# Activations loaded feature-major and used before their norm is known, in the first stage of a two-block kernel

## The chip, the cores and the metric

The kernel runs on one core of a Trainium2 chip. The metric is the device time of one execution in microseconds (us), median of three runs. TensorE multiplies, VectorE and ScalarE prepare its operands, GpSimd does little here, and SyncE issues nearly all loads.

## The reference

There are 256 tokens of 1024 features (`x`) and 256 memory rows (`mem`). Only the first step of the first block matters here:

```python
h = rmsnorm(x, g_mix)                      # x * rsqrt(mean(x*x) + 1e-6) * g_mix
proj = h @ w_in                            # 1024 x (1732 + 3*1024) columns
q_s, k_s, v_s, q_d, k_d, v_d, q_i, k_i, w_i, q_m, gate_logits = split(proj)
# q_s, k_s, q_d, k_d, q_i, k_i go through rope; q_m does not
m = rmsnorm(mem, g_mem)
mem_k, mem_v = split(m @ w_mem_kv)
o_mem = attention(q_m, mem_k, mem_v)       # beside a sliding-window and a top-k attention
gates = sigmoid(gate_logits + b_gate)
```

Behind it come the three gated branches, an MLP and the whole second block; nothing of those is edited. The factor 1/rms belongs to a row (a token). It can therefore be applied to the rows of `x`, or to the rows of a product `x*g @ w`.

## The kernel before, in words

**Weights.** All weights stream through a ring of three slots, in "units" of 1 MB (2048 f32 per partition). For precision each unit is split in two: ScalarE rounds it to `hi` (fp32r), VectorE subtracts to get the rest, `lo`. The same is done to the activations (`hT_hi`, `hT_lo` for `x`; `two` for the memory). A product is three passes: hi x hi, hi x lo, lo x hi. So each unit costs ScalarE one rounding (`round_unit`) and VectorE one low part (`low_unit`), and TensorE waits for them (`have`, semaphores `hi_ready` and `split_ready`).

**Units of the first stage.** ("proj", 0) to ("proj", 5) are pairs: 512 columns of `w_in`, four of the eight k tiles per unit, tokens as output rows, 24 products of 128x512 a unit. ("proj", 6) holds the last 196 columns of `proj`, among them most of q_m. Then two units of `w_mem_kv`, and 12 gate units. Each engine's list of work is written out by hand in program order; semaphores join the lists.

**Activations.** `x` and `mem` are loaded row by row. VectorE or ScalarE takes the mean square of a row, ScalarE the root (`sd`), VectorE scales the row by 1/rms and by the gain, TensorE turns it in 128x128 tiles into PSUM, ScalarE rounds it to hi and VectorE makes lo. `g_mix` is spread over the partitions by a product with ones (`spread_gain`), `g_mem` by a broadcast load. Small vectors (gate bias, two of the second block) are loaded as rows and turned by TensorE.

**Behind the projections.** VectorE applies rope in three parts (640, 320 and 320 columns) and writes `roped`; TensorE turns this (13 tiles x 2, the semaphore `roped_ready`) between the two halves of gate unit 0, `gate(0, 0)` and `gate(0, 1)`. Then the attentions are woven with the other gate units.

Of the kernel before, what the change touches and what calls it, by code (L numbers as in the profile page):

```python
# [21 lines left out]
F32 = mybir.dt.float32  # L22
# [3 lines left out]
ACT = mybir.ActivationFunctionType  # L26
# [14 lines left out]
GAIN_ROW = 96  # L41
WARM_START = 4
WARM_FIRST = 1
# [10 lines left out]
N_PROJ = -(-C_GATE // UC)  # L54
WIDE_PROJ = N_PROJ - 1
# [4 lines left out]
T_QS, T_KS, T_QD, T_KD, T_QI, T_KI, T_QM, N_TURN = 0, 4, 5, 7, 8, 10, 11, 13  # L60
# [18 lines left out]
V_B1, V_PE, N_COLV = KT * N_VEC, KT * N_VEC + 4, KT * N_VEC + 4 + 32  # L79
# [56 lines left out]
def plan_tiles():  # L136
# [29 lines left out]
    names += norm(0) + [("p", g, b) for g in range(2) for b in range(NB)]  # L166
    names += half_norm(1, 0) + [("p", 2, 0)] + half_norm(1, 1) + [("p", 2, 1), ("vec",)]
    names += [("p", 3, b) for b in range(NB)]
# [32 lines left out]
    for seq, name in enumerate(names):  # L201
# [13 lines left out]
        elif name[0:3] == ("n", 1, 1):  # L215
            bank = 6 + name[3]
# [8 lines left out]
        elif name[0] == "vec":  # L225
            bank = 5
# [62 lines left out]
def by_token(name):  # L289

    if name[0] in ("w1", "w3"):
        return name[1] in TOK and name[2] == 0
    return name[0] in ("proj", "sv") or name in (("mu", 0), ("mu", 1), ("kv", KV_ORDER[0]), ("kv", KV_ORDER[1]))
# [21 lines left out]
def width(name):  # L315

    return KT * (3 * NH if name == ("qg", 0) else UC)
# [27 lines left out]
def rounded_rows(n, b, h):  # L345

    at = 4 * n + 2 * b + h
    return at if at else 1


def rows_made(n, b, h):

    at = sum(3 if m in SHARED else 4 for m in range(n)) + 2 * b + h + 1
    return at - (n in SHARED and b)
# [10 lines left out]


# [26 lines left out]
def two_blocks(nc, t, out):  # L393
    ctx = ExitStack()
    with ctx:  # L395
# [47 lines left out]
        one_row = sb("one_row", [P, P])  # L443
# [11 lines left out]
        rstd = sb("rstd", [P, NB])  # L455
        row_max = sb("row_max", [P, PROBS, 8])
# [50 lines left out]
        qkT = take(at, N_TURN, S)  # L507
# [8 lines left out]
        def gate_tile(i):  # L516
# [48 lines left out]
        first_in, first_hi, first_lo = ([sem(f"first_{what}{u}") for u in range(2)] for what in ("in", "hi", "lo"))  # L565
        g_mix_in, g_mix_ready, g_mem_in = sem("g_mix_in"), sem("g_mix_ready"), sem("g_mem_in")
        g_mix_zeroed, ident_made = sem("g_mix_zeroed"), sem("ident_made")
        turned_by_dve = sem("turned_by_dve")
        tile_done = sem("tile_done")
        tile_read = [sem(f"tile_read{i}") for i in range(8)]  # L570
        x_in = [[sem("x_in00"), sem("x_in01")], [sem("x_in1")]]
        mem_in, ident_in, const_in, vec_in, rel_in, sink_ld, pos_in = (
            sem(n) for n in ("mem_in", "ident_in", "const_in", "vec_in", "rel_in", "sink_ld", "pos_in"))
# [164 lines left out]
        def _(sp):  # L738
            for h in range(2):
                sp.dma_start(resid[:, 0, h * 512:(h + 1) * 512], t["x"][0, 0:P, h * 512:(h + 1) * 512]  # L740
                             ).then_inc(x_in[0][h], 16)

# [130 lines left out]
            for i in range(5, N_PROJ):  # L873
                load(("proj", i))
# [2579 lines left out]
```

## Time and profile before

| what | value |
|---|---|
| time, median of three runs | 1348.73 us (1348.46 to 1349.33) |
| profiled execution, span from first to last instruction | 1347.0 us |
| TensorE busy, share of the span | 1336.4 us, 99% |
| VectorE busy | 1043.8 us, 77% |
| ScalarE busy | 657.3 us, 49% |
| DMA, mean rate over the span | 199 GB/s |

The profile has no second time for the profiled execution itself. The span is what its engines show; the measured median is 1.7 us longer, and that holds what lies before the first and behind the last instruction.

### The profile page before, as it was taken

How to read it: one execution, taken by the hardware profiler on the slowest of the kernel's cores; microseconds unless marked ns; L12 is line 12 of the kernel's file. 1: busy time of each engine (PE TensorE's matmuls, PEld its weight loads, DVE VectorE, ACT ScalarE, POOL GpSimd, SP SyncE). 2: the span in 40 equal slices, each digit the busy share in tenths (PEclk: the TensorE clock that was granted, in tenths of full speed). 3: DMA queues.
4: the chain of work that ended last, by engine and by line, in shares of the span. 5: the costliest groups of instructions: out<-in, count | busy, mean ns of one | idle time of the engine just before them, and what ended most of it. 6: DMA issues, size and time to landing. Idle time of an engine off the chain costs nothing.

```text
span 1347.0 us, 21379 instructions
## 1 busy us (share of the span) xinstructions
PE 1336.4 (99%) x8305; PEld 1199.3 (89%) x8305; DVE 1043.8 (77%) x1538; ACT 657.3 (49%) x824; POOL 76.9 (6%) x87
## 2 busy tenths in 40 slices
PE   9999999999999999999999999999999999999997
PEld 7999988888899999899889999889999887899996
DVE  8879697777877778669987778767777878777777
ACT  6667544333444344554353434444444478643433
POOL 0000150000000000100020000100000100200001
PEclk9999999999999999999999999999999999999999
DMA  9543647776567767565566656766656540466651
GB/s 335 161 155 119 242 158 226 233 244 213 192 219 252 264 208 243 187 192 186 174 215 209 207 198 231 245 212 227 210 189 216 163 157 30 164 228 205 209 197 63
DMA packets 183741, 268.64 MB, mean 199 GB/s; under 512 B 5917, under 2 KB 148673, under 8 KB 183408
## 3 DMA queue, kind: packets, MB, share of 16 engines
q1 hardware_dynamic: 178510, 249.95, 56.1%
q0 software_dynamic: 4368, 16.44, 3.6%
q10 hardware_dynamic: 786, 1.18, 0.4%
q8 instruction: 53, 0.87, 0.3%
q14 instruction: 24, 0.20, 0.0%
HBM read 262.32 MB, written 4.19 MB: 198 GB/s over the span
## 4 chain that ended last, share of the span: by engine, by line
PE 98%; DVE 1%; DMA 0%; ACT 0%; SPq 0%; issue 0%; POOL 0%; POOLq 0%; DVEq 0%
PE bank L920 95%; PE bank L943 3%; DMA ring<-in_w_in 0%; DVE stats L2478 0%; DVE resid L2473 0%; ACT split L1934 0%; DVE resid L3254 0%; ACT xn L1943 0%; SPq L740 0%; ACT sd L1875 0%; DVE resid L2506 0%; DVE resid L2519 0%; POOL resid L3407 0%; POOLq L395 0%; DVE resid L3249 0%
## 5 line engine op out<-in xcount | busy, mean ns | idle before, releaser
L920 PE MATMUL bank<-hT,split 128*128 128x256 f32 (+2 forms) x4472 | 672.9, 311 | 0.0
L920 PEld LDWEIGHTS bank<-hT,split 128*128 128x128 f32 (+1 forms) x4472 | 626.6, 191 | 47.9 <-issue 3.3
L1865 ACT ACTIVATE split<-ring 128x2048 fp32r<-128x2048 f32 (+1 forms) x220 | 420.6, 1914 | 467.1 <-PE bank L920 460.6
L2426 DVE TENSOR_TENSOR split<-ring,split 128x2048 fp32r<-128x2048 f32 x216 | 492.5, 2281 | 177.8 <-ACT split L1865 176.8
L920 PE MATMUL bank<-split,hid_hi 128*128 128x512 f32 x992 | 271.3, 380 | 0.0
L920 PEld LDWEIGHTS bank<-split,hid_hi 128*128 128x128 f32 x992 | 183.1, 189 | 23.8 <-issue 0.3
L920 PE MATMUL bank<-split,hT 128*128 128x512 f32 (+1 forms) x744 | 167.9, 379 | 0.2 <-ACT split L1934 0.2
L920 PEld LDWEIGHTS bank<-split,hT 128*128 128x128 f32 x744 | 134.6, 190 | 21.3 <-issue 3.8
L920 PE MATMUL bank<-split,hid_lo 128*128 128x512 f32 x496 | 151.4, 379 | 0.0
L2796 DVE TENSOR_REDUCE act_out<-bank 128x256 f32<-128x512 f32 x188 | 128.7, 686 | 23.2 <-PE bank L920 22.7
L920 PEld LDWEIGHTS bank<-split,hid_lo 128*128 128x128 f32 x496 | 93.7, 189 | 13.2
L2803 DVE TENSOR_TENSOR hid_lo<-hid,hid_hi 128x256 fp32r<-128x256 f32 (+1 forms) x113 | 51.5, 456 | 3.9
L920 PE MATMUL bank<-arena 64*128 64x256 f32 (+6 forms) x442 | 49.6, 321 | 0.0
L920 PEld LDWEIGHTS bank<-arena 64*128 64x128 f32 (+3 forms) x442 | 36.5, 168 | 9.1 <-issue 4.2
L2953 DVE SCALAR_TENSOR_TENSOR hid<-act_out 128x256 f32<-128x256 f32 x80 | 34.0, 426 | 9.3 <-DVE act_out L2796 5.3
L2801 DVE CAST hid_hi<-hid 128x256 fp32r<-128x256 f32 (+1 forms) x113 | 35.0, 309 | 3.9
L920 PE MATMUL bank<-two,hid_hi 128*128 128x512 f32 x96 | 31.7, 381 | 0.0
L1887 ACT ACTIVATE hT<-bank 128x512 fp32r<-128x512 f32 x31 | 18.5, 596 | 26.6 <-PE bank L943 26.6
L3295 POOL TENSOR_TENSOR resid<-resid,gain_rows 128x512 f32<-128x512 f32 x6 | 7.7, 1277 | 405.5 <-ACT resid L1900 402.1
L2533 DVE TENSOR_TENSOR hT<-bank,hT 128x512 fp32r<-128x512 f32 x32 | 21.7, 687 | 10.3 <-ACT hT L1887 9.5
L3287 POOL TENSOR_TENSOR split<-ring,split 128x768 fp32r<-128x768 f32 (+2 forms) x4 | 10.2, 2546 | 304.7 <-DVE split L2438 304.7
L2294 ACT ACTIVATE arena<-arena,neg_max 128x128 f32<-128x128 f32 (+1 forms) x56 | 24.7, 451 | 2.4 <-DVE neg_max L3134 2.4
(253 smaller groups left out, 889.4 us busy)
## 6 DMA issues: line engine op xcount, KB each, us to landing
ring<-in_ffn_w SPq DMA_DIRECT2D x126, 1024.0 KB, 5.1
ring<-in_w_in SPq DMA_DIRECT2D x17, 1024.0 KB, 5.2
ring<-in_w_mlp_in SPq DMA_DIRECT2D x16, 1024.0 KB, 6.1
ring<-in_w_mlp_out SPq DMA_DIRECT2D x16, 1024.0 KB, 4.8
ring<-in_sgu_w_in SPq DMA_DIRECT2D x16, 1024.0 KB, 5.4
ring<-in_sgu_w_out SPq DMA_DIRECT2D x8, 1024.0 KB, 4.7
ring<-in_ffn_w SPq DMA_DIRECT2D x12, 512.0 KB, 4.5
ring<-in_w_out SPq DMA_DIRECT2D x4, 1024.0 KB, 4.8
```

Of the source, the lines that this page charges most:

```text
L920: ins = pe.matmul(o, lhsT, rhs, start=start, stop=stop)
L943: return pe.transpose(o, a, ident[0:n, 0:n])
L1865: act.activation(halves(q if i is None else q + BODY, n)[0], ring[:, u % SLOTS, 0:n], ACT.Copy).then_inc(hi_ready, 1)
L1887: act.activation(hi[:, 4 * h:4 * h + 4, b * P:(b + 1) * P], o[:, :].rearrange("p (k s) -> p k s", k=4), ACT.Copy).then_inc(hT_rounded, 1)
L2294: ins = act.activation(s, s, ACT.Exp, bias=neg_max[:, m, k:k + 1], scale=-1.0, accum_out=row_sum[:, m, k:k + 1])
L2426: dve.tensor_tensor(lo, ring[:, u % SLOTS, 0:n], hi.bitcast(F32), ALU.subtract).then_inc(split_ready, 1)
L2533: dve.tensor_tensor(lo[place], o[:, :].rearrange("p (k s) -> p k s", k=4), hi[place].bitcast(F32), ALU.subtract).then_inc(frees(name), 1)
L2796: return dve.tensor_reduce(in_order(dst), parts_last, AX.X, ALU.add)
L2801: dve.tensor_copy(hi, raw).then_inc(hid_rounded, 1)
L2803: return dve.tensor_tensor(lo, raw, hi.bitcast(F32), ALU.subtract)
L2953: dve.scalar_tensor_tensor(out=raw, in0=s1, scalar=0.5, in1=s3, op0=ALU.mult, op1=ALU.mult).then_inc(hid_made, 1)
L3287: pool.tensor_tensor(lo[:, n:UNIT], ring[:, u % SLOTS, n:UNIT], hi[:, n:UNIT].bitcast(F32), ALU.subtract).then_inc(split_ready, 1)
```

## The change

1. **Layout.** The host hands over `x` and `mem` a second time, feature-major (`xT`, `memT`: 128 partitions x 8 k tiles x 256 tokens), and all small vectors as 76 columns in one array (`cols`). The row-major copies are still loaded, later: `x` for its mean square and as the residual, `mem` for its mean square. The host only rearranges.
2. **No norm ahead of the product.** hi and lo are made of `x*g` (`round_columns` on ScalarE, `low_columns` on VectorE, one k tile at a time). The turns of `x` and `mem`, and of the small vectors, are gone.
3. **1/rms behind it.** For token-row outputs it is a scale in ScalarE's copy out of PSUM. For feature-row outputs (q_m and the memory keys) a 128x128 diagonal of 1/rms is multiplied by a matrix of ones (`spread`), copied (`factor_ready`), and VectorE multiplies by it (`by_spread`).
4. **h once more.** The gate units need true h: VectorE multiplies `xT` by gain and factor (eight instructions), then ScalarE and VectorE make hi and lo of all of it anew (`h_hi`, `h_lo`).
5. **The first three units in seven pieces** (`PIECES`: unit, first k, last k), the loads of `xT` between them; TensorE uses each piece for both token halves as soon as it is split. Warm-up products go from 4 + 1 to 8.
6. **Widths.** Units 4 and 5 are 452 columns wide instead of 512, and unit 6 holds the 256 columns of q_m with features as output rows. q_m needs no turn: 11 tiles x 2 instead of 13 x 2.

Core of the diff:

```diff
@@ loads, SyncE @@
+            load_columns(0)
+            load_piece(0)
+            load_piece(1)
+            load_columns(1)
+            load_piece(2)
...
             load(("proj", 3))
+            for b in range(NB):
+                sp.dma_start(resid[:, b, :], t["x"][0, b * P:(b + 1) * P, :]).then_inc(x_in[b], 16)
+            load(("proj", 4))
             sp.dma_start(const[:, P:N_CONST], t["consts"][:, P:N_CONST]).then_inc(const_in, 16)
+            sp.dma_start(memT, t["memT"]).then_inc(memT_in, 16)
+            load(("proj", 5))
+            sp.dma_start(mem_rows, t["mem"][0].rearrange("(b p) d -> p b d", p=P)).then_inc(mem_in, 16)
+            load(("proj", 6))
@@ TensorE @@
+            def spread(i):
+                pe.wait_ge(diag_ready, i + 1)
+                place = open_tile(("spread", i))
+                for b in range(NB):
+                    ins = mm(place[:, b * P:(b + 1) * P], ones[:, :], diag[:, i, b, :], True, True)
...
+            whole(3)
+            spread(0)
+            o = [open_tile(("p", 2, b)) for b in range(NB)]
+            whole(4)
+            whole(5)
             have(("proj", WIDE_PROJ))
-            for b in range(NB):
-                n = C_GATE - WIDE_PROJ * UC
-                place = open_tile(("p", 3, b))
-                up_tok_split(place[:, 0:n], parts(("proj", WIDE_PROJ), KT), n, b).then_inc(tile_done, 1)
+            for f in range(2):
+                place = open_tile(("qm", f))
+                up_T_split(place[:, 0:S], parts(("proj", WIDE_PROJ), KT), f * P, P).then_inc(tile_done, 1)
+            spread(1)
+            pe.wait_ge(mem_lo, KT)
...
+            pe.wait_ge(h_lo, 1)
             gate(0, 0)
@@ ScalarE @@
+                act.activation(hi[:, k, :], cols[:, k, :], ACT.Copy, scale=colv[:, gain + k:gain + k + 1]).then_inc(made, 1)
...
+            for b in range(NB):
+                rows_deviation(1, b)
+            for b in range(NB):
+                copy_proj(1, b)
             round_unit(("proj", 6))
...
+            act.activation(hT_hi.rearrange("p k s -> p (k s)"), xn_flat, ACT.Copy).then_inc(h_hi, 1)
@@ VectorE @@
+                dve.scalar_tensor_tensor(out=lo[:, k, :], in0=cols[:, k, :], scalar=colv[:, gain + k:gain + k + 1],
+                                         in1=hi[:, k, :].bitcast(F32), op0=ALU.mult, op1=ALU.subtract).then_inc(made, 1)
...
+            factor_ready(0)
+            dve.wait_ge(x_lo, KT)
+            for k in range(KT):
+                ins = dve.scalar_tensor_tensor(out=xT[:, k, :], in0=xT[:, k, :], scalar=colv[:, V_GX + k:V_GX + k + 1],
+                                               in1=factor[:, 0, :], op0=ALU.mult, op1=ALU.mult)
+            ins.then_inc(h_scaled, 1)
             low_unit(("proj", 6))
+            rows_factor(1)
+            for f in range(2):
+                by_spread(0, qkT[:, T_QM + f, :], ("qm", f))
             low_unit(("memkv", 0))
...
             low_unit(("memkv", 1))
+            dve.wait_ge(h_hi, 1)
+            dve.tensor_tensor(hT_lo.rearrange("p k s -> p (k s)"), xn_flat, hT_hi.rearrange("p k s -> p (k s)").bitcast(F32),
+                              ALU.subtract).then_inc(h_lo, 1)
...
             low_unit(("gate", 0))
+            factor_ready(1)
+            for f in range(2):
+                by_spread(1, kmT[:, f, :], ("mk", f))
```

The order of VectorE's work from unit 5 to the first rope, before. L2426 is a low part (of units 4, 5 and 6, then memory unit 0), L2457 scales memory rows, L2533 takes the low part of turned memory.

```order
L2426 TENSOR_TENSOR split<-ring,split 128x2048 [waits hi_ready]
L2452 RECIPROCAL rstd<-sd 128x1 [waits sd_ready,g_mem_in,mem_in]
L2457 SCALAR_TENSOR_TENSOR xn<-shared_rows,rstd,gain_rows 128x512 [waits dve_step]
L2457 SCALAR_TENSOR_TENSOR xn<-shared_rows,rstd,gain_rows 128x512
L2452 RECIPROCAL rstd<-sd 128x1 [waits sd_ready]
L2457 SCALAR_TENSOR_TENSOR xn<-shared_rows,rstd,gain_rows 128x512 [waits dve_step]
L2457 SCALAR_TENSOR_TENSOR xn<-shared_rows,rstd,gain_rows 128x512
L2426 TENSOR_TENSOR split<-ring,split 128x2048 [waits hi_ready] x2
L2533 TENSOR_TENSOR two<-bank,two 128x4x128 [waits tile_done,hT_rounded] x4
L2592 COPY colv<-bank 128x60 [waits tile_done]
L2595 TENSOR_SCALAR colv<-colv 128x24 [waits tile_read5]
L2426 TENSOR_TENSOR split<-ring,split 128x2048 [waits dve_step,hi_ready]
L2607 TENSOR_TENSOR arena<-arena,trig 128x640 [waits tile_read1,tile_read0,trig_ready]
```

The same stretch after. L2420 is a low part (width 1808 for unit 5, then unit 6, then memory unit 0), L2436 the memory columns, L2579 the scaling of `xT`, L2456 the diagonal of 1/rms, L2468 the multiply of the two query tiles.

```order
L2436 SCALAR_TENSOR_TENSOR two<-shared_rows,colv,two 128x256 [waits mem_hi] x8
L2420 TENSOR_TENSOR split<-ring,split 128x1808 [waits hi_ready]
L2462 COPY act_out<-bank 128x256 [waits tile_done]
L2579 SCALAR_TENSOR_TENSOR xn<-xn,colv,act_out 128x256 [waits dve_step,x_lo]
L2579 SCALAR_TENSOR_TENSOR xn<-xn,colv,act_out 128x256 x7
L2420 TENSOR_TENSOR split<-ring,split 128x2048 [waits hi_ready]
L2455 RECIPROCAL rstd_mem<-sd 128x1 [waits sd_ready]
L2456 TENSOR_SCALAR act_out<-const,rstd_mem 128x128 [waits dve_step]
L2455 RECIPROCAL rstd_mem<-sd 128x1 [waits sd_ready]
L2456 TENSOR_SCALAR act_out<-const,rstd_mem 128x128 [waits dve_step]
L2468 TENSOR_TENSOR arena<-bank,act_out 128x256 [waits tile_done] x2
L2420 TENSOR_TENSOR split<-ring,split 128x2048 [waits hi_ready]
L2596 TENSOR_TENSOR arena<-arena,trig 128x640 [waits tile_read1,tile_read0,trig_ready]
```

The eight scaling instructions now stand ahead of the low part of unit 6, and the low part of memory unit 0 stands behind a multiply that waits (`tile_done`) for TensorE's products of unit 6.

TensorE around unit 6, before (the small vectors turned, unit 6, memory unit 0):

```order
L943 MATMUL bank<-const,shared_rows 128x3 [waits vec_in]
L943 MATMUL bank<-const,shared_rows 128x3 x7
L943 MATMUL bank<-const,shared_rows 128x4
L943 MATMUL bank<-const,shared_rows 128x32
L920 MATMUL bank<-split,hT 128x196 [waits tile_read2,split_ready]
L920 MATMUL bank<-split,hT 128x196 x23
L920 MATMUL bank<-split,hT 128x196 [waits tile_read3]
L920 MATMUL bank<-split,hT 128x196 x23
L920 MATMUL bank<-two,split 128x256 [waits tile_read6,tile_read0,split_ready]
```

And after (unit 5, unit 6 with features as rows, the second spread, memory unit 0):

```order
L937 MATMUL bank<-split,hT 128x452 [waits hi_ready]
L937 MATMUL bank<-split,hT 128x452 x15
L937 MATMUL bank<-split,hT 128x452 [waits split_ready]
L937 MATMUL bank<-split,hT 128x452 x7
L937 MATMUL bank<-hT,split 128x256 [waits tile_read0,split_ready]
L937 MATMUL bank<-hT,split 128x256 x23
L937 MATMUL bank<-hT,split 128x256 [waits tile_read1]
L937 MATMUL bank<-hT,split 128x256 x23
L937 MATMUL bank<-act_out,ones 128x128 [waits diag_ready]
L937 MATMUL bank<-act_out,ones 128x128
L937 MATMUL bank<-two,split 128x256 [waits tile_read2,split_ready,mem_lo]
```

The turns are gone; `split_ready` of memory unit 0 is reached only when VectorE has passed the multiply above.

VectorE later, after: low part of memory unit 1, low part of h, second rope; then the low part of gate unit 0, the copy of the second factor and the memory keys (the tile that gate unit 0 needs free).

```order
L2420 TENSOR_TENSOR split<-ring,split 128x2048 [waits hi_ready,dve_step]
L2615 TENSOR_TENSOR hT<-xn,hT 128x2048 [waits h_hi]
L2596 TENSOR_TENSOR arena<-arena,trig 128x2x160 [waits tile_read3,tile_read2]
...
L2420 TENSOR_TENSOR split<-ring,split 128x2048 [waits hi_ready,dve_step]
L2462 COPY act_out<-bank 128x256 [waits tile_done]
L2468 TENSOR_TENSOR arena<-bank,act_out 128x256 [waits dve_step,tile_done]
L2468 TENSOR_TENSOR arena<-bank,act_out 128x256 [waits tile_done]
L2596 TENSOR_TENSOR arena<-arena,trig 128x2x160
```

Before, no other work than rope stood between these low parts.

## Rows read from the trace of the kernel before

**Rows 1.** The page, chain that ended last: share of the span by engine.
```profile
PE 98%; DVE 1%; DMA 0%; ACT 0%; SPq 0%; issue 0%; POOL 0%; POOLq 0%; DVEq 0%
```

**Rows 2.** Windows: busy time of each engine (x instructions), granted clock, DMA share, GB/s.
```profile
0.00:66.86 66.86, 63.77 (x389) 55.52 (x390) 54.73 (x87) 43.53 (x55) 2.90 (x11) 0.97 0.73 249
```

**Rows 3.** Timeline of TensorE: start, length of the merged group, what, how many.
```profile
8.74 3.74 PE L920 MATMUL bank<-split,hT 128*128 128x512 f32 x10
...
15.71 22.69 PE L920 MATMUL bank<-split,hT 128*128 128x512 f32 x104
...
38.24 0.60 PE L943 MATMUL bank<-const,xn 128*128 128x128 f32 x4
...
45.14 5.60 PE L920 MATMUL bank<-split,hT 128*128 128x196 f32 x48
...
50.58 5.55 PE L920 MATMUL bank<-two,split 128*128 128x256 f32 x48
...
55.96 5.52 PE L920 MATMUL bank<-split,two 128*128 128x256 f32 x48
...
64.00 2.57 PE L943 MATMUL bank<-const,shared_rows 128*128 128x128 f32 x22
...
66.86 2.92 PE L920 MATMUL bank<-hT,split 128*128 128x256 f32 x24
```

**Rows 4.** Windows again, around the first products: third from the right is PEclk.
```profile
7.00:8.00 1.00, 0.80 (x5) 0.65 (x6) 0.85 (x3) 0.72 (x1) 0.00 (x0) 0.91 1.03 387
...
8.00:11.00 3.00, 3.00 (x10) 2.46 (x10) 2.86 (x4) 2.25 (x3) 0.00 (x0) 0.50 1.03 393
...
11.00:12.00 1.00, 1.00 (x6) 0.82 (x5) 1.00 (x2) 0.97 (x4) 0.00 (x0) 0.89 1.07 416
```

**Rows 5.** Timeline of ScalarE; in brackets the idle time before and what ended it.
```profile
8.75 1.06 ACT L1934 ACTIVATE split<-ring 128x1024 fp32r<-128x1024 f32 x1 [1.03 <-DMA ring<-in_w_in]
...
23.48 1.92 ACT L1865 ACTIVATE split<-ring 128x2048 fp32r<-128x2048 f32 x1 [0.84 <-DMA ring<-in_w_in]
...
27.67 1.06 ACT L1950 ACTIVATE xn<-shared_rows 128x1024 f32<-128x1024 f32 x1 [2.27 <-DMA shared_rows<-in_mem]
...
30.42 0.58 ACT L1924 ACTIVATE arena<-bank 128x512 f32<-128x512 f32 x1
...
113.34 1.70 ACT L2024 ACTIVATE xn<-xn,row_rcp 128x256 f32<-128x256 f32 x4
```

**Rows 6.** Timeline of TensorE: the gain of g_mix spread over the partitions.
```profile
2.93 2.62 PE L920 MATMUL bank<-shared_rows,one_row 97*128 97x512 f32 x4
```

**Rows 7.** Timeline of VectorE, and last the page's group of 128x256 three-operand work.
```profile
23.89 0.16 DVE L2399 CAST pos_f<-pos_i 128x2 f32<-128x2 int32 x1
...
26.61 2.28 DVE L2426 TENSOR_TENSOR split<-ring,split 128x2048 fp32r<-128x2048 f32 x1
...
40.29 1.29 DVE L2533 TENSOR_TENSOR two<-bank,two 128x512 fp32r<-128x512 f32 x2 [2.66 <-ACT two L1887]
...
45.82 2.29 DVE L2426 TENSOR_TENSOR split<-ring,split 128x2048 fp32r<-128x2048 f32 x1
...
48.03 0.82 DVE L2607 TENSOR_TENSOR arena<-arena,trig 128x640 f32<-128x640 f32 x1
...
52.96 2.29 DVE L2426 TENSOR_TENSOR split<-ring,split 128x2048 fp32r<-128x2048 f32 x1
...
60.44 0.48 DVE L2607 TENSOR_TENSOR arena<-arena,trig 128x320 f32<-128x320 f32 x1
...
63.39 0.17 DVE L2634 TENSOR_SCALAR wsc<-arena 128x8 f32<-128x8 f32 x1
...
L2953 DVE SCALAR_TENSOR_TENSOR hid<-act_out 128x256 f32<-128x256 f32 x80 | 34.0, 426 | 9.3 <-DVE act_out L2796 5.3
```

**Rows 8.** Issue of unit 2 (SyncE's queue), and its time to landing.
```profile
4.78 7.37 SPq L807 DMA_DIRECT2D ring<-in_w_in  x2
...
ring<-in_w_in SPq DMA_DIRECT2D x1, 1024.0 KB, 10.7
```

More of the change, by code:

```diff
@@ L40 @@
 AHEAD = SLOTS - 1
-GAIN_ROW = 96
-WARM_START = 4
-WARM_FIRST = 1
+WARM_START = 8
 PROBS = 4
@@ L345, in rounded_rows @@
 def rounded_rows(n, b, h):
-    at = 4 * n + 2 * b + h
-    return at if at else 1
+    return 4 * (n - 2) + 2 * b + h + 1
 def rows_made(n, b, h):
-    at = sum(3 if m in SHARED else 4 for m in range(n)) + 2 * b + h + 1
+    at = sum(3 if m in SHARED else 4 for m in range(2, n)) + 2 * b + h + 1
     return at - (n in SHARED and b)
@@ L364, in gain_loads, with piece_at @@
     return 16 * (n - 1) if n < 4 else 16 * (2 * n - 4)
+def piece_at(j):
+    return sum(k1 < 4 for _, _, k1 in PIECES[:j + 1])
 def both(n, half):
@@ L1211, in _, with piece @@
-            owed[0] += 1
-            for u in range(2, WIDE_PROJ):
+            def piece(j):
+                u, k0, k1 = PIECES[j]
+                ks, last = range(k0, k1), k1 == 4
+                if u < 2:
+                    pe.wait_ge(x_hi, 4 * u + k1)
+                if last:
+                    pe.wait_ge(hi_ready, u + 1)
+                else:
+                    pe.wait_ge(piece_hi, piece_at(j))
+                for b in range(NB):
+                    some(u, b, 0, 0, ks)
+                if u < 2:
+                    pe.wait_ge(x_lo, 4 * u + k1)
+                for b in range(NB):
+                    some(u, b, 0, 1, ks)
+                if last:
+                    have(("proj", u))
+                else:
+                    pe.wait_ge(piece_lo, piece_at(j))
+                for b in range(NB):
+                    ins = some(u, b, 1, 0, ks, stop=u == 1)
+                    if u == 1 and last:
+                        ins.then_inc(tile_done, 1)
+                owed[0] += last
@@ L1214, in _, with whole @@
+            def whole(u):
+                pe.wait_ge(hi_ready, u + 1)
+                for b in range(NB):
+                    some(u, b, 0, 0)
+                    some(u, b, 0, 1)
                 have(("proj", u))
                 for b in range(NB):
-                    if u % 2 == 0:
-                        o[b] = open_tile(("p", u // 2, b))
-                    for j, (w, a) in enumerate(((0, 0), (1, 0), (0, 1))):
-                        if u == WIDE_PROJ - 1 and j:
-                            turn_rows(1, b, j - 1)
-                        ins = some(u, b, w, a, stop=u % 2 == 1 and j == 2)
+                    ins = some(u, b, 1, 0, stop=u % 2 == 1)
@@ L1972, in _ @@
+            for b in range(NB):
+                copy_proj(1, b)
             round_unit(("proj", 6))
@@ new lines, in rows_factor, with factor_ready @@
+            def rows_factor(n):
+                made = (rstd, rstd_mem)[n]
+                for b in range(NB):
+                    dve.wait_ge(sd_ready, NB * n + b + 1)
+                    link(dve.reciprocal(made[:, b:b + 1], sd[:, b:b + 1]))
+                    ins = dve.tensor_scalar(diag[:, n, b, :], ident, made[:, b:b + 1], None, ALU.mult)
+                ins.then_inc(diag_ready, 1)
+            def factor_ready(i):
+                o = tile_ready(dve, ("spread", i))
+                link(dve.tensor_copy(factor[:, i, :], o[:, 0:S]))
+                dve.sem_inc(frees(("spread", i)), 1)
```

378 lines of the change are left out of this document (145 added, 233 removed).

## The prediction

> **What bounds the kernel now.** I read the chain that ended last first: TensorE holds 98% of it [rows 1]. So the time is a queue of matmuls, and a change counts by what it takes from or adds to that queue, products or waits. The windows put the whole edit in the first 66.9 us, where TensorE is busy 63.8 of 66.86 us and VectorE 54.7 [rows 2]: TensorE leads, but VectorE is a close second, and every unit of weights needs both. The timeline of TensorE comes next [rows 3]: real products begin at 8.74, and from 15.71 to the second half of gate unit 0 at 66.86 nothing interrupts them. The clock rows show one stretch at half speed, behind the sparse work at 5 to 7 us [rows 4]. After 66.86 both kernels issue the same work, so **the start of that second gate half (66.86 now) is my ruler**: its shift is the change of the whole time, unless something later waits.
>
> **What TensorE loses and gains.** The 104 products of 128x512 from 15.71 take 22.53 us to the next group, 0.2166 each [rows 3]. 24 of the 96 products of units 0 to 3 are done by 15.71, so these end at 15.71 + 72 x 0.2166 = 31.3. After the change: the piece (0,2,4) ends at about the bytes of the second half of unit 0 now, whose wait for the ring ends at 8.75, and is rounded in 1.06 [rows 5]: products resume there at 9.8, five pieces of 12 products (2.6 each) end at 22.8, unit 3 (24 products, 5.2) at 28.0. **3.3 us ahead.** ScalarE and VectorE keep up there: two columns and a 1024 piece cost VectorE about 0.72 + 1.2 a piece, under 2.6.
> The column load is many short rows; no row shows it alone. Bounds: with x (3 us), or 6 us, since even then the piece at 9.8 is only about 1 us later, and that is lost again in the wait below. I take nothing.
> Units 4 and 5 become 452 wide: by columns 0.191 instead of 0.2166, 48 of them 9.2 us, a gain of 1.2; nothing if the weight load bound them, but 196- and 256-column products both take 0.113 (5.44 and 5.38 for 48 [rows 3]), so the load binds only below 256. The query memory product goes from 48x196 (5.44) to 48x256 (5.38): equal. Removed: 16 turns of memory and the small vectors (with their 20 products 38.24 to 45.14; about 2.6), and 4 of 26 turns behind gate 0 (64.00 to 66.86: 0.11 each, 0.44). Added: four small f32 products in two spreads. Bounds per product: 0.11 (a turn of the same shape [rows 3]) and 0.33 (a 512-wide one by columns, [rows 6]); I take 0.25, 0.5 per spread. TensorE alone would reach unit 6 at 28.0 + 0.5 + 9.2 = **37.7**, and the ruler at 37.7 + 5.4 + 0.5 + 10.8 + 2.7 + 2.4 = 59.5: 7.4 us sooner.
>
> **What VectorE gets.** It now has 24 column operations of 128x256 (x, memory, scaling), a second low part of h (2048), four multiplies by a spread factor and two factor copies. Price of one: the page's 128x256 row of that kind is 0.426 long; instructions in a row start 0.07 to 0.08 before the last one's end (a 2048 low part is 2.29 long, the next begins 2.21 later) [rows 7], so 0.36. Not below 0.33, not above 0.43. What goes away (turned low parts, row scaling) is less: VectorE idles 2.66 ahead of 40.29 now [rows 7], and loses this slack.
> I walk its queue. Loads: the last piece ends at the bytes of unit 2 now, landed 4.78 + 10.7 = 15.5 [rows 8]. From there 1 MB costs 2.8 us: 393 GB/s [rows 4] gives 2.7, and now the memory rows land 4.2 behind unit 4 (ScalarE's waits end at 23.48 and 27.67 [rows 5]) with 1.5 MB between. So unit 3 lands 18.4, the added rows of x 21.2, unit 4 (0.88 MB) 23.7, constants 24.4, memory columns 27.2, unit 5 29.7, memory rows 32.5, unit 6 35.3.
> VectorE: unit 4 rounded at 25.4; low part 1.95 -> 27.35; angles 2.72 [rows 7] -> 30.1; memory columns 2.9 -> 33.0 (ScalarE has rounded them at 30.4, at 0.40 each [rows 5]); unit 5 1.95 -> 34.95; factor 0.45; scaling of x 2.9 -> 38.3. ScalarE's queue meets it: memory rows squared 32.5 to 35.25 (27.67 to 30.42 now [rows 5]), two copies 36.4, unit 6 rounded 38.3. Low part of unit 6 -> **40.6**. TensorE, there at 37.7, waits 2.9 us.
> Unit 6's products end at 46.0. Behind the waiting multiply of the second query tile VectorE has queued the low part of memory unit 0, and TensorE waits for that: 0.45 + 2.25 -> 48.7, of which the second spread covers 0.5. Now this unit starts at 50.58 [rows 3]: still 1.9 ahead. Then VectorE alone leads: rope of 640 columns 4.93, low part 2.21 -> 55.9 (TensorE idle 54.1 to 55.9), low part of h 2.21, rope 3.0, gate 0 2.21 -> 63.3; factor and first memory key tile 0.8 -> 64.1, where gate 0 may open its bank (TensorE idle from 61.3); second tile 0.4, rope 2.95 -> 67.45 [rows 7]. The turns start at 67.5 instead of 64.00, 22 of them take 2.4: **ruler 69.9 against 66.86, +3.0 us**. Column operations at 0.33 or 0.43 move it by -0.6 or +1.4, loads a microsecond late by +1.
> **The clock.** Now TensorE, after its last early product, has little but eight turns until 8.74, and the granted clock reads 0.50 from 8 to 11, that is 1.2 instead of 2.4 GHz; 0.89 from 11 to 12 [rows 4]. By the rows it was 3.4 us long (0.18 of slice 7 to 8, three whole, 0.22 of 11 to 12), and half its work was lost, 1.7 us. The change puts waits of 2.9, 2.2, 1.8 and 2.8 us where there was none. One drop in unit 6 is on the path whole (+1.7); one in memory unit 0 hides in the 1.8 wait; one at gate 0 costs 0.8 beyond the rope it waits for. I take the first alone, +1.7.
> The Trainium skill, "TensorE: Matmul & The Clock Gate", section "HAM oscillation — how this bites in real kernels", says that bursts parted by waits start cold again and again. By that rule, the trace agreeing so far as its one such gap did lower the clock, all four bursts would start cold and the sum come to up to 3.0 + 4 x 1.7 = 9.8 us.
> **Sum:** 3.0 + 1.7 = +4.7. The profiled span is 1347.0, so 1351.7; the median 1348.73 has 1.7 us around the span, which the change doesn't touch: **1353.4 us**.
>
> **The rivals.**
> 1. *The same chain, the clock stays up* (or its loss is hidden): +3.0, 1351.7. For it: no wait is as long as the sparse stretch now. Against: they come in a row.
> 2. *VectorE's list starts sooner.* If loads run 2 us ahead or ScalarE's unit 6 isn't late, the chain to unit 6 shortens to TensorE's arrival, 37.7 instead of 40.6; the waits behind it stay, being VectorE's own work and TensorE's answer: +0.1 to +1.5, about 1349.7, no change that can be told.
> 3. *The other side: VectorE doesn't bind and TensorE's shorter queue stands:* 7.4 us sooner, 1341.3. It decides where the low parts are ready when TensorE comes, at 37.7 and 43.6; the second is against the queue order itself, since memory unit 0's low part stands behind a multiply that needs unit 6's last product. Gains above 0.2% (2.7 us, about what a measurement of this kernel can tell from no change) need some 6 us of VectorE's list to go.
> 4. *Every wait leaves TensorE cold, or loads come 3 us late:* the clock row's 1.7 four times with nothing hidden is 3.0 + 6.8 = +9.8, half of it hidden +6.4; loads alone +6: about 1355 to 1358.5.
>
> **How the numbers follow.** Forecast 0.48, rival 1 0.21, rival 2 0.15, rival 3 0.06, rival 4 0.10. The predicted time is the forecast's, 1353.4; its own range with rival 1 is 1350.6 to 1355.6. The range of 8 in 10 leaves out rival 3 and most of rival 4 and reaches into rival 2: 1349.4 to 1356.2. "Slower" begins at 1351.4: the forecast, rival 4 and two thirds of rival 1 make 0.72; a third of rival 1 and nearly all of rival 2 are "same", 0.21; faster 0.07.
>
> **What would show it.** TensorE's first product near 5 to 6 us and unit 3's end near 28: right front. A TensorE wait of 2 to 3 us ahead of the 24+24 query products (128x256), ended by VectorE's low part; another ahead of memory unit 0 with VectorE's multiply and low part in it; waits ahead of memory unit 1 and gate 0; the turns near 67.5 or later: right chain. A granted clock near 0.5 in one of the slices from 38 to 70: right clock term. I am wrong if VectorE shows waits on ScalarE or loads of several us there instead of work, if the column operations are far from 0.36, or if a wait appears behind 70 us.

## The result and the profile after

The changed kernel takes **1352.84 us** (median of 8 runs, 1351.74 to 1356.28) against 1348.89 (8 runs, 1348.14 to 1349.33) for the kernel before; the ratio is 1.0033, 95% interval 1.0024 to 1.0042. It is slower by 4 us. The forecast was 1353.4, with a range of 1349.4 to 1356.2.

The profiled execution has a span of 1351.1 us against 1347.0. In its chain TensorE's share fell from 98% [rows 1] to 94%:

```profile
PE 94%; DVE 3%; DMA 1%; issue 1%; ACT 0%; SPq 0%; POOL 0%; POOLq 0%; DVEq 0%
```

TensorE's timeline after, to be read against [rows 3] (start, length, what, count, and in brackets the idle time before it and what ended it):

```profile
6.21 23.15 PE L937 MATMUL bank<-split,hT 128*128 128x512 f32 x96 [1.37 <-ACT split L1931]
29.20 0.61 PE L937 MATMUL bank<-act_out,ones 128*128 128x128 f32 x4
29.57 9.41 PE L937 MATMUL bank<-split,hT 128*128 128x452 f32 x48
40.48 5.62 PE L937 MATMUL bank<-hT,split 128*128 128x256 f32 x48 [1.51 <-DVE split L2420]
...
48.87 5.60 PE L937 MATMUL bank<-two,split 128*128 128x256 f32 x48 [2.31 <-issue]
55.95 5.62 PE L937 MATMUL bank<-split,two 128*128 128x256 f32 x48 [1.49 <-DVE split L2420]
64.43 4.54 PE L937 MATMUL bank<-hT,split 128*128 128x256 f32 x24 [2.85 <-DVE arena L2468]
68.81 2.57 PE L960 MATMUL bank<-const,shared_rows 128*128 128x128 f32 x22
71.17 2.92 PE L937 MATMUL bank<-hT,split 128*128 128x256 f32 x24
```

TensorE has less to do and idles more: waits of 1.51, 2.31, 1.49 and 2.85 us stand ahead of unit 6 (40.48), memory units 0 and 1 (48.87, 55.95) and gate unit 0 (64.43). Before there were none. For the wait of 2.31 the profile names no engine ("issue"); that it is VectorE's low part, which ends at 48.76 (below), is my reading, and experiment 3 tests it. The second gate half, the ruler, begins at 71.17 instead of 66.86: +4.3 us; the span grew by 4.1. Behind 80 us neither kernel's TensorE has a wait that the list of waits shows.

VectorE's timeline in the same stretch:

```profile
24.63 2.04 DVE L2420 TENSOR_TENSOR split<-ring,split 128x1808 fp32r<-128x1808 f32 x1 [1.77 <-ACT split L1858]
...
29.29 3.25 DVE L2436 SCALAR_TENSOR_TENSOR two<-shared_rows,colv,two 128x256 fp32r<-128x256 f32 x8
...
34.97 3.25 DVE L2579 SCALAR_TENSOR_TENSOR xn<-xn,colv,act_out 128x256 f32<-128x256 f32 x8
38.15 2.28 DVE L2420 TENSOR_TENSOR split<-ring,split 128x2048 fp32r<-128x2048 f32 x1
...
43.46 0.42 DVE L2468 TENSOR_TENSOR arena<-bank,act_out 128x256 f32<-128x256 f32 x1 [2.25 <-PE bank L937]
46.14 0.42 DVE L2468 TENSOR_TENSOR arena<-bank,act_out 128x256 f32<-128x256 f32 x1 [2.26 <-PE bank L937]
46.48 2.28 DVE L2420 TENSOR_TENSOR split<-ring,split 128x2048 fp32r<-128x2048 f32 x1
...
53.60 2.29 DVE L2420 TENSOR_TENSOR split<-ring,split 128x2048 fp32r<-128x2048 f32 x1
...
61.07 2.29 DVE L2420 TENSOR_TENSOR split<-ring,split 128x2048 fp32r<-128x2048 f32 x1
...
67.47 0.16 DVE L2627 TENSOR_SCALAR wsc<-arena 128x8 f32<-128x8 f32 x1
```

From 24.63 to 41 it has no gap over 0.2 us. It then idles 2.25 us twice, in front of the two multiplies (L2468) that wait for TensorE's query tiles, and TensorE pays for the second by waiting until the low part queued behind it (46.48) is done. From 46.14 to rope's end at 67.47 it has no gap over 0.2 us.

The clock behind the longest wait (columns as in [rows 4]; the third from the right is the granted clock):

```profile
64.00:66.00 2.00, 1.57 (x11) 1.60 (x12) 2.00 (x6) 1.13 (x1) 0.00 (x0) 0.82 0.71 169
66.00:68.00 2.00, 2.00 (x11) 2.00 (x11) 1.93 (x9) 0.80 (x1) 0.00 (x0) 0.50 1.01 354
68.00:70.00 2.00, 2.00 (x17) 2.00 (x16) 2.00 (x2) 0.93 (x3) 0.00 (x0) 0.83 0.04 9
```

It fell to half while gate unit 0 ran: 24 products took 4.38 us to the next group, where 24 of them take 2.84 at full clock (71.17 to 74.01).

### The profile page after: what moved, and what is told of

Its sections match the earlier page's. It is cut to its first block, busy times and chain, and to the rows that moved or that the text cites. A ratio compares the mean times of both kernels' runs of the same rounds, so it can differ in the third digit from the quotient of the medians.

```text
span 1351.1 us, 21306 instructions
## 1 busy us (share of the span) xinstructions
PE 1333.0 (99%) x8266; PEld 1197.1 (89%) x8266; DVE 1043.9 (77%) x1551; ACT 660.8 (49%) x833; POOL 76.0 (6%) x86
## 4 chain that ended last, share of the span: by engine, by line
PE 94%; DVE 3%; DMA 1%; issue 1%; ACT 0%; SPq 0%; POOL 0%; POOLq 0%; DVEq 0%
PE bank L937 91%; PE bank L960 3%; DMA ring<-in_w_in 1%; DVE split L2420 1%; DVE stats L2483 0%; DVE resid L2478 0%; DVE xn L2579 0%; DVE two L2436 0%; DVE shared_rows L2602 0%; DVE split L2447 0%; DVE hT L2615 0%; ACT split L1858 0%; SPq L866 0%; SPq L871 0%; DVE resid L3247 0%
## 5 line engine op out<-in xcount | busy, mean ns | idle before, releaser
L937 PE MATMUL bank<-hT,split 128*128 128x256 f32 (+2 forms) x4520 | 680.2, 311 | 4.4 <-DVE arena L2468 2.9
L937 PEld LDWEIGHTS bank<-hT,split 128*128 128x128 f32 (+1 forms) x4520 | 633.6, 191 | 52.8 <-issue 6.3
L1858 ACT ACTIVATE split<-ring 128x2048 fp32r<-128x2048 f32 x219 | 418.2, 1911 | 476.1 <-PE bank L937 461.3
L2420 DVE TENSOR_TENSOR split<-ring,split 128x2048 fp32r<-128x2048 f32 (+1 forms) x215 | 489.6, 2278 | 179.0 <-ACT split L1858 178.0
L937 PE MATMUL bank<-split,hT 128*128 128x512 f32 (+1 forms) x696 | 160.5, 385 | 1.4 <-ACT split L1931 1.4
L937 PEld LDWEIGHTS bank<-split,hT 128*128 128x128 f32 x696 | 130.2, 191 | 22.3 <-issue 6.1
```

Source lines behind the costliest of these rows:

```text
L937: ins = pe.matmul(o, lhsT, rhs, start=start, stop=stop)
L1858: act.activation(halves(q if i is None else q + BODY, n)[0], ring[:, u % SLOTS, 0:n], ACT.Copy).then_inc(hi_ready, 1)
L2420: dve.tensor_tensor(lo, ring[:, u % SLOTS, 0:n], hi.bitcast(F32), ALU.subtract).then_inc(split_ready, 1)
```

## The experiments

All times are medians beside runs of the kernel before on the same chip (1348.8 to 1349.0). The bracket behind a time gives the number of runs, the lowest and the highest; the bracket behind a ratio is its 95% interval. A timeline shows one execution; where that one lies a microsecond or more from the median, its time is given.

**1. Fill the wait ahead of gate unit 0.**

```diff
+            keep_warm(13)
             pe.wait_ge(h_lo, 1)
             gate(0, 0)
```

> 13 warm-up products (bf16, zeros) fill TensorE's wait ahead of gate unit 0; nothing else changes. Clock theory: the granted clock fell there because TensorE stood still for 3.0 us, and the first gate half took 4.4 us instead of 2.7. Kept busy, the clock stays at 1.00, the gate half takes 2.7, the turns start when rope is done, near 67.5 instead of 68.8, and the whole is 1.2 to 1.4 us shorter than the changed kernel. Rival, that the gate half is slow for another reason (its operands are being read or written by VectorE at the same time): it stays near 4.4 and the time doesn't move.

Measured: 1354.06 (4 runs, 1352.12 to 1354.67), ratio 1.0042 (1.0026 to 1.0059). TensorE's timeline:

```profile
49.05 7.22 PE L937 MATMUL bank<-two,split 128*128 128x256 f32 x48 [2.31 <-issue]
56.13 5.62 PE L937 MATMUL bank<-split,two 128*128 128x256 f32 x48
...
64.61 2.92 PE L937 MATMUL bank<-hT,split 128*128 128x256 f32 x24
```

The gate half now takes 2.9 us at a granted clock of 1.00, with the same work on VectorE beside it. So what made it slow was the clock and not the rival, its operands in use. That the filled wait kept the clock up is not shown by this run: in experiment 2 the same wait of 2.85 us stands unfilled, and the gate half also takes 2.9. A burst is a row of products between two waits, and a cold one ran at half clock; here that was memory unit 0 (7.22 us, not 5.60). Its loss is hidden, since memory unit 1 still starts at 56.13, and this execution took 1352.12. The other three took 1353.94 to 1354.67, so the median rose by 1.2 where a fall of 1.2 to 1.4 was expected; no trace shows what they lost. See experiment 9.

**2. Leave out the scaling of x** (the gate units then see x without gain and 1/rms).

```diff
-            for k in range(KT):
-                ins = dve.scalar_tensor_tensor(out=xT[:, k, :], ...)
-            ins.then_inc(h_scaled, 1)
+            dve.sem_inc(h_scaled, 1)
```

> The eight VectorE instructions that scale x by gain and 1/rms are left out (the gate units then see unscaled x). VectorE's list is 3.2 us shorter ahead of unit 6. Theory that VectorE's list alone sets unit 6: its products start when TensorE arrives, near 39.0 instead of 40.5, -1.5 us on the whole. Theory that ScalarE's queue stands close behind it: unit 6 is rounded only at 37.7, so its low part ends at 39.9, and the gain is 0.5 us. I expect the second.

Measured: 1352.68 (5 runs, 1351.39 to 1355.38), ratio 1.0037 (1.0023 to 1.0051). The execution shown took 1351.39.

```profile
39.92 5.62 PE L937 MATMUL bank<-hT,split 128*128 128x256 f32 x48 [2.65 <-DVE split L2420]
```

Unit 6 starts at 39.92 instead of 40.48: 3.2 us less work on VectorE gave 0.56 us. VectorE now stands idle for 2.61 us ahead of unit 6's low part (37.58), until ScalarE has rounded the unit. So at unit 6 the two queues are close; taking work from one alone gives little.

**3. Low part of memory unit 0 ahead of the query multiplies.**

```diff
+            low_unit(("memkv", 0))
             for f in range(2):
                 by_spread(0, qkT[:, T_QM + f, :], ("qm", f))
-            low_unit(("memkv", 0))
```

> One swap on VectorE: the low part of memory unit 0 goes ahead of the two multiplies of the query tiles. Theory (a queue order, not an amount of work): memory unit 0 starts right behind the second spread, near 46.4 instead of 48.9; VectorE then leads again, and every later step up to rope's end comes about 2.2 us sooner; the whole is 2.2 us shorter than the changed kernel, about 1350.6. Rival, that VectorE's total work is what counts: its wait only moves, memory unit 1 still starts near 55.9 and the time stays.

Measured: 1351.33 (10 runs, 1349.69 to 1352.90), ratio 1.0020 (1.0011 to 1.0030): 1.5 us less than the changed kernel. The execution shown took 1352.42.

```profile
40.58 7.25 PE L937 MATMUL bank<-hT,split 128*128 128x256 f32 x48 [1.88 <-DVE split L2420]
...
48.03 5.61 PE L937 MATMUL bank<-two,split 128*128 128x256 f32 x48
```

The wait of 2.31 ahead of memory unit 0 is gone; it follows the spread directly. In this execution unit 6 ran partly cold (7.08 us to the next group instead of 5.46), which took 1.6 of the 2.2 us back, and gate unit 0 ran cold as in the changed kernel. The time over ten runs gave two thirds of what was expected.

**4. The long rope ahead of the query multiplies too.**

```diff
             low_unit(("proj", 6))
             rows_factor(1)
-            for f in range(2):
-                by_spread(0, qkT[:, T_QM + f, :], ("qm", f))
             low_unit(("memkv", 0))
...
             link(rope(C_QS, 10, ...))
+            for f in range(2):
+                by_spread(0, qkT[:, T_QM + f, :], ("qm", f))
             low_unit(("memkv", 1))
```

> The low part of memory unit 0 and the 640-column rope both go ahead of the multiplies of the query tiles, so that VectorE has no wait during unit 6 (it has two of 2.25 us now). Theory: rope's end moves by both waits, about 4.5 us, to 63.0; turns start there, the gate half keeps its place between; the whole is 4.3 us shorter than the changed kernel and near the kernel before, 1348.2 to 1349.0. Rival (total work, or ScalarE's copies and roundings, bind): less than 2.5 us comes back.

Measured: **1347.60** (10 runs, 1347.21 to 1350.38), ratio 0.9995 (0.9986 to 1.0005): 5.2 us less than the changed kernel and level with the one before.

```profile
40.84 8.24 PE L937 MATMUL bank<-hT,split 128*128 128x256 f32 x48 [3.66 <-DVE split L2420]
...
49.28 5.60 PE L937 MATMUL bank<-two,split 128*128 128x256 f32 x48
...
65.87 2.92 PE L937 MATMUL bank<-hT,split 128*128 128x256 f32 x24
```

Unit 6 ran cold almost throughout (8.08 us), and it cost nothing: VectorE no longer waits for its end, so the loss lies beside rope. No work was removed; two waits of VectorE's queue were. Rope's end comes at 63.32 instead of 67.47, 4.15 us sooner where 4.5 was expected; the rest of the 5.2 is about what the cold gate half had cost, which here takes 2.9 us. Against experiment 9, where the clock is kept up in the old order, the new order is worth 4.4 us. This is the strongest evidence for the queue order.

**5. All lists reordered** (VectorE: angles ahead of unit 4's low part, x scaled ahead of unit 5's, the short ropes behind gate 0 and the memory keys; ScalarE: unit 6 ahead of the memory squares, memory unit 0 ahead of the sine; constants loaded earlier).

```diff
             rows_factor(0)
-            low_unit(("proj", 4))
             angles()
+            low_unit(("proj", 4))
...
+            round_unit(("proj", 6))
             for b in range(NB):
                 rows_deviation(1, b)
...
+            low_unit(("gate", 0))
+            factor_ready(1)
+            for f in range(2):
+                by_spread(1, kmT[:, f, :], ("mk", f))
...
             link(rope(C_QD, 5, ...))
-            low_unit(("gate", 0))
-            factor_ready(1)
-            for f in range(2):
-                by_spread(1, kmT[:, f, :], ("mk", f))
```

> No work is removed. VectorE: angles ahead of unit 4's low part; scaling of x ahead of unit 5's; low parts of units 5, 6 and memory unit 0, then the 640 rope, then the query multiplies, memory unit 1, h's low part, gate 0, the memory key multiplies, the two short ropes. ScalarE rounds unit 6 ahead of the squares of the memory rows and memory unit 0 ahead of the sine. The constants are loaded ahead of unit 4. TensorE's order is that of the changed kernel. Theory (waits from queue order, 10 us of idle TensorE in the changed kernel): unit 6 starts on TensorE's arrival near 38 to 39, memory units 0 and 1 and gate 0 follow without waits of over 0.5 us, rope's end near 61.5 to 62.5; TensorE then waits for rope about 3 to 4 us ahead of the turns (the gate's first half ends near 58.5), so the second gate half starts near 64.5 instead of 71.2: the whole 5 to 7 us shorter than the changed kernel, 1346 to 1347.5. Rival (total work of VectorE is the bound whatever the order): no better than the swap of the rope alone, 1347.6.

Measured: 1350.48 (10 runs, 1348.89 to 1351.79), ratio 1.0012 (1.0002 to 1.0021). A miss by 3 us or more, and worse than experiment 4.

```profile
40.47 5.60 PE L937 MATMUL bank<-hT,split 128*128 128x256 f32 x48 [1.69 <-ACT arena L1916]
...
64.56 4.29 PE L960 MATMUL bank<-const,shared_rows 128*128 128x128 f32 x22 [3.34 <-DVE shared_rows L2600]
68.60 2.92 PE L937 MATMUL bank<-hT,split 128*128 128x256 f32 x24
```

Two things went other than I had walked them. Unit 6 did not start near 39: its wait ended on ScalarE's copy (L1916) out of the banks that unit 6 needs, which the new order had put behind unit 6's own late landing (35.1) and the squares. And memory unit 0 was rounded at 42.7, so rope's end came at 64.4, not 62. The waits had been gathered into one of 3.34 us ahead of the turns, and that one left the 22 turns cold (4.04 us instead of 2.4).

**6. And TensorE does both halves of gate 0 ahead of the turns.** Against experiment 5:

```diff
             gate(0, 0)
+            gate(0, 1)
             pe.wait_ge(roped_ready, 1)
...
-            gate(0, 1)
+            gate(1, 0)
```

> As e5_lists, and TensorE does both halves of gate unit 0 ahead of the turns and the first half of gate unit 1 right behind them, ahead of the index scores (ScalarE's copies and the bank order follow). Theory: the wait for rope is filled by the second gate half, the first gate half of unit 1 covers ScalarE's copies of the turns; 2.5 us less again than e5_lists, 1343 to 1345, faster than the kernel before by 0.3 to 0.4%. Rival: something behind the index scores (which come later against TensorE's place) waits, and the time is that of e5_lists or more.

Measured: 1347.10 (11 runs, 1346.77 to 1347.46), ratio 0.9988 (0.9979 to 0.9997). The wait for rope is filled, 0.66 us left of 3.34, and 3.4 us came back:

```profile
64.39 2.62 PE L960 MATMUL bank<-const,shared_rows 128*128 128x128 f32 x22 [0.66 <-DVE shared_rows L2603]
```

Of the 3.4 us, 1.6 are the 22 turns, which run at full clock again (2.42 us to the next group instead of 4.04). The rival has a part too: behind the turns TensorE now waits 0.96 us ahead of index scores (71.56). The absolute time missed its range by 2 us; the two late steps of experiment 5 are unchanged.

**7. Leave out the second rounding and low part of h** (the gate units see x*g without 1/rms).

```diff
-            act.activation(hT_hi..., xn_flat, ACT.Copy).then_inc(h_hi, 1)
+            act.sem_inc(h_hi, 1)
...
-            dve.tensor_tensor(hT_lo..., ALU.subtract).then_inc(h_lo, 1)
+            dve.sem_inc(h_lo, 1)
```

> The changed kernel without the second rounding and second low part of h: the gate units use x*g without 1/rms. VectorE loses one instruction of 2.2 us between memory unit 1 and the second rope, which is on its leading chain by my reading. Theory: gate unit 0 and rope's end come 2.2 us sooner, 1350.6 on the whole. Rival, that TensorE's place behind memory unit 1 binds there: under 1 us, since gate 0 can't begin before 61.4.

Measured: 1351.79 (10 runs, 1349.71 to 1352.72), ratio 1.0019 (1.0010 to 1.0028).

```profile
40.53 8.47 PE L937 MATMUL bank<-hT,split 128*128 128x256 f32 x48 [3.29 <-DVE split L2420]
...
58.85 5.62 PE L937 MATMUL bank<-split,two 128*128 128x256 f32 x48 [1.50 <-DVE split L2420]
65.14 2.92 PE L937 MATMUL bank<-hT,split 128*128 128x256 f32 x24 [0.66 <-DVE arena L2468]
```

From the start of memory unit 1 to gate unit 0 it is 6.29 us here and 8.48 in the changed kernel: the 2.2 us of one VectorE instruction are on the path whole. The median fell by 1.1 only; in the profiled execution unit 6 ran cold and, as VectorE waits for it there, cost 2.9 us.

**8. The first unit in halves again.**

```diff
-PIECES = ((0, 0, 1), (0, 1, 2), (0, 2, 4), (1, 0, 2), ...
+PIECES = ((0, 0, 2), (0, 2, 4), (1, 0, 2), ...
```

> The first unit in two halves again instead of 1+1+2 k tiles, x's first four k tiles loaded ahead of it. Theory (what happens before unit 6 is hidden, since TensorE waits there for VectorE): TensorE's first product comes about 1 us later than 6.2, unit 3 ends up to 1 us later, unit 6 still starts near 40.5 and the time does not move. Rival: each microsecond at the front is one on the whole, about 1353.8.

Measured: 1352.92 (5 runs, 1352.75 to 1354.65), ratio 1.0033 (1.0020 to 1.0047).

```profile
8.48 23.67 PE L936 MATMUL bank<-split,hT 128*128 128x512 f32 x96 [3.64 <-ACT split L1930]
31.99 0.61 PE L936 MATMUL bank<-act_out,ones 128*128 128x128 f32 x4
...
41.60 5.52 PE L936 MATMUL bank<-hT,split 128*128 128x256 f32 x48
```

The first product comes 2.3 us later and unit 3 ends 2.8 us later, more than expected. Unit 6 starts 1.1 us later, without a wait: 1.7 of the 2.8 us are hidden by TensorE's wait, the rest is not. The execution shown took 1353.94, a microsecond more than the profiled one of the changed kernel; the median didn't move. Five runs do not tell the two readings apart.

**9. The clock kept up in all four waits.**

```diff
+            keep_warm(6)
             have(("proj", WIDE_PROJ))
```

That is the first of four: six small products ahead of unit 6, nine and six ahead of the memory units, 13 ahead of gate unit 0.

> The changed kernel with 6, 9, 6 and 13 warm-up products in its four waits (ahead of unit 6, memory units 0 and 1, gate unit 0). The waits for VectorE are as long, only the clock is kept up. Theory: nothing between 30 and 72 us runs at half clock, the turns start near 67.6, the time is the changed kernel's without its clock term, 1351.4 to 1352.0, and its runs scatter no more than those of the kernel before. Rival: the clock term was small on average, and the time stays at 1352.8 (a filler that starts late can itself delay a product by up to 1 us).

Measured: **1352.04** (9 runs, 1351.65 to 1353.78), ratio 1.0025 (1.0015 to 1.0035).

```profile
40.78 5.62 PE L937 MATMUL bank<-hT,split 128*128 128x256 f32 x48 [2.35 <-DVE split L2424]
...
49.16 5.59 PE L937 MATMUL bank<-two,split 128*128 128x256 f32 x48 [0.37 <-issue]
...
56.25 5.62 PE L937 MATMUL bank<-split,two 128*128 128x256 f32 x48 [0.18 <-DVE split L2424]
...
64.74 2.92 PE L937 MATMUL bank<-hT,split 128*128 128x256 f32 x24
...
70.34 2.92 PE L937 MATMUL bank<-hT,split 128*128 128x256 f32 x24
```

```profile
40.00:52.00 12.00, 10.80 (x85) 9.55 (x87) 7.42 (x12) 7.93 (x6) 0.00 (x0) 1.00 0.44 130
52.00:64.00 12.00, 11.68 (x88) 9.61 (x89) 11.86 (x21) 5.96 (x6) 0.00 (x0) 1.00 0.42 134
64.00:76.00 12.00, 11.70 (x99) 10.48 (x97) 9.96 (x21) 5.91 (x10) 0.00 (x0) 1.00 0.69 218
```

Every burst starts 0.3 us later than it did in the changed kernel, none runs cold. What is left is +3.1 us on the kernel before: the waits for VectorE. By this the clock adds 0.8 us to the median (1352.84 less 1352.04; the two intervals overlap, so this is an estimate). Seven of nine runs now lie between 1351.65 and 1352.17, at a mean granted clock of 0.999; two lie at 1353.4 and 1353.8, at 0.998, so the runs still scatter by 2.1 us, more than the 1.5 of the kernel before beside them, against the expectation. The changed kernel's slowest run, 1356.28, has the lowest mean clock, 0.994; its other seven lie within 2.1 us.

**10. The lists of experiment 6 with ScalarE's queue mended.** Against experiment 6:

```diff
-            round_unit(("proj", 6))
-            for b in range(NB):
-                rows_deviation(1, b)
             for b in range(NB):
                 copy_proj(1, b)
+            rows_deviation(1, 0)
+            round_unit(("proj", 6))
+            rows_deviation(1, 1)
             ahead = ORDER[UNITS[("memkv", 0)]:]
...
-            rows_factor(1)
             low_unit(("memkv", 0))
+            rows_factor(1)
```

> As e6_lists_and_gate, with ScalarE's queue mended: there its copies of the second pair of tiles stood behind unit 6 and the memory squares, so TensorE waited for their banks until 40.3, and memory unit 0 was rounded only at 42.7. Now: copies, squares of the first memory half, unit 6, squares of the second half, memory unit 0; VectorE takes memory unit 0's low part ahead of the diagonal. Theory: unit 6 starts on its low part near 39.3, rope's end near 62.5 instead of 64.3, the whole 1.2 to 1.8 us less than e6_lists_and_gate, about 1345.5. Rival (loads: unit 6 lands at 35): no more than 0.5 us.

Measured: **1345.36** (9 runs, 1345.03 to 1345.74), ratio 0.9974 (0.9964 to 0.9983). It beats both kernels.

```profile
39.55 5.62 PE L937 MATMUL bank<-hT,split 128*128 128x256 f32 x48 [0.90 <-DVE split L2423]
...
51.30 5.62 PE L937 MATMUL bank<-split,two 128*128 128x256 f32 x48 [0.32 <-DVE split L2423]
...
62.96 2.62 PE L960 MATMUL bank<-const,shared_rows 128*128 128x128 f32 x22 [0.65 <-DVE shared_rows L2603]
65.37 2.94 PE L937 MATMUL bank<-hT,split 128*128 128x256 f32 x24
```

At the four old places waits of 0.90 and 0.32 us are left of 1.51, 2.31, 1.49 and 2.85. Three stand at new ones: 1.05 ahead of unit 5's last products (36.85), 0.65 ahead of the turns, 0.96 ahead of index scores (70.12). All of the change is in: the layout, the late norm, the seven pieces. Its runs scatter over 0.7 us.

## Why the prediction was right

Step by step, predicted and found in the profiled execution:

| step | predicted | found |
|---|---|---|
| first product | 5 to 6 | 6.21 |
| end of unit 3 | 28.0 | 29.20 |
| unit 6 starts | 40.6 | 40.48 |
| memory unit 0 | 48.7 | 48.87 |
| memory unit 1 | 55.9 | 55.95 |
| gate unit 0 | 64.1 | 64.43 |
| rope's end | 67.45 | 67.47 |
| turns | 67.5, without the clock's loss | 68.81 |
| ruler | 69.9, with the clock 71.6 | 71.17 |

- **The chain** was right in place and in its sum, though the first wait is 1.5 us and not 2.9. Experiment 9 measures it with little of the clock in it: +3.1 us on the median where the sum said +3.0 (the ruler of its one profile is 3.5 later). Experiments 3 and 4 show that the waits come from the order of VectorE's list, 7 that its work there is on the path one for one.
- **The clock term** was mis-sized and misplaced. I took one drop in unit 6, whole, +1.7. In the profiled execution the clock fell at gate unit 0 and cost 1.3 there (turns at 68.81 instead of rope's end plus 0.1), where I had allowed 0.8; over the runs the term is estimated at 0.8 (experiment 9). That 1353.4 came within 0.6 us of the median is the chain's doing, not this term's. The place varies: unit 6 (experiments 3, 4 and 7), memory unit 0 (1 and 2), gate unit 0 (the changed kernel, 3 and 8), the turns (5). A drop in memory unit 0 is hidden by the next wait, as predicted: in experiment 1 memory unit 1 still starts at 56.13. The prediction weighed a rule of the Trainium skill, "TensorE: Matmul & The Clock Gate", section "HAM oscillation — how this bites in real kernels", that bursts parted by waits start cold again and again: four cold bursts, up to +6.8 us. The runs agree in part. A cold burst turns up in the profile of the changed kernel, behind its longest wait, 2.85 us, and in other places in the experiments' profiles; but each profile shows one such burst, two in experiment 3, and never all four. The kernel of that section has longer waits between its bursts than the four of the changed kernel, so this case is no full test of it. Nor does one profile stand for all runs: its mean granted clock is 0.998, that of the other seven runs 0.994 to 0.997, so most of them were probably at half clock for longer.
- **The front** gave 2.1 us, not 3.3. Products there ran at half speed until about 11 us (below), and the columns let ScalarE start only at 4.92. That was the chance of this execution: in seven others with the same front unit 3 ended at 27.4 to 27.8, ahead of the 28.0 that was predicted. The error vanished in the wait ahead of unit 6, 1.5 instead of 2.9 long.
- **The column operations** cost 0.40 (eight in 3.25), not 0.36, inside the bounds given, which made the sixteen ahead of unit 6 about 0.6 us longer. VectorE's list began 0.8 us sooner than walked (unit 4's low part at 24.63, not 25.4), and ScalarE rounded unit 6 at 37.7 rather than 38.3. That these nearly cancel is luck. The four f32 products took 0.37 us per spread, not 0.5.
- **Rival 3**, that TensorE's shorter queue stands, came half true in experiment 10: with the lists in another order the same work gives 3.6 of the 7.4 us that TensorE alone was reckoned to save. What keeps the rest is, by its busy time, in the main VectorE (the third sum of each row, behind PE and PEld); no run tests this:

```profile
28.00:40.00 12.00, 10.05 (x54) 9.26 (x53) 10.95 (x19) 11.38 (x18) 0.00 (x0) 1.00 0.89 296
40.00:52.00 12.00, 11.68 (x105) 11.49 (x104) 11.49 (x19) 8.79 (x9) 0.00 (x0) 1.00 0.65 214
52.00:64.00 12.00, 11.35 (x102) 11.16 (x101) 11.70 (x27) 7.21 (x9) 0.00 (x0) 1.00 0.56 176
```

  It works 10.95, 11.49 and 11.70 of each 12 us. Of the 1.9 us it stands idle there, 1.3 are two waits for ScalarE (0.41 ahead of unit 6's low part at 37.20, 0.88 ahead of memory unit 0's at 40.37).
- **Left open:** the remaining 0.9 us ahead of unit 6 in experiment 10 hang in its profile on the load, which lands at 35.26 and is rounded and split at once (ScalarE to 37.17, VectorE to 39.49), but no run moves it. That experiment 5 timed 2.9 us worse than 4 rests on one profile each: the ruler is 2.7 later, 1.1 of it rope's end and 1.6 the cold turns.

## What to carry to other kernels

Before work is taken from the bounding engine, walk the second engine's list through the same stretch with start times. Here VectorE was busy 32.7 of the 39.4 us from 24 us to rope's end, and is busy 37.5 of 43.5 after: 4.8 us more work, and still 6.0 us idle where it was 6.7. So its slack did not take up the added work, because two waits of 2.25 us for TensorE stood in its list, and a saving of 7 us reckoned for TensorE alone became a loss of 4. In a hand-written list, look for an instruction that waits for the engine it feeds, with that engine's next operand queued behind it; moving two such waits behind the next operands was worth 4.4 to 5.2 us at no cost. And count each new wait of TensorE twice, once as time and once as a chance that the next burst runs at half clock.

## What the runs showed of the hardware

- **The granted clock can read 1.00 ahead of its first recorded change while the products run at half speed.** In the changed kernel the rows for 4 to 12 us say 1.00:

```profile
4.00:8.00 4.00, 2.63 (x6) 1.50 (x5) 2.56 (x6) 2.85 (x6) 0.00 (x0) 1.00 1.04 383
8.00:12.00 4.00, 4.00 (x14) 3.22 (x13) 3.27 (x6) 3.62 (x6) 0.00 (x0) 1.00 1.05 396
```

  But the 14 products counted from 8 to 12 us are too few for it: three starts in the timeline lie at 7.20, 7.63 and 8.48, 0.43 us and twice that apart, the pace of 1.2 GHz, where full clock gives 0.217. The first warm-up products are 0.42 to 0.43 apart as well, before and after. For the first microseconds the spacing of the products is to be read, not the column.
- **The cold stretch at the start differs between executions of the same front.** Unit 3 ends at 29.2, 28.9 and 29.0 in three profiled executions and at 27.4 to 27.8 in seven others. Behind it the cold burst moves as well, but between kernels that differ by an edit; no kernel has two traces. The changed kernel's runs lie 4.5 us apart (2.1 without the slowest) against 1.2 before, with the waits filled (experiment 9) 2.1, with short waits (experiment 10) 0.7.
- **Products of 452 columns take 0.193 us**: in experiment 8, where unit 6 follows without a wait, 48 of them take 9.24 us (32.36 to 41.60). That is by columns (452 of 512 of 0.2166 is 0.191), with no floor from the weight load, as the prediction assumed. The f32 products of one spread, four in the trace, take 0.37 us together.
- The 76 small columns (38 KB in 128 rows, on ScalarE's queue) landed 4.1 us after their issue, and the 0.25 MB of x issued beside them in 3.9.
